# An HGRN2 and sliding-window trunk on eight cores: the bounds' exponential behind the first splits, and 14 warm-up matmuls

**Profile.** How to read it: one execution, slowest core, us unless ns; L and a number is a source line. 1 busy time by engine, 2 the same in 40 slices (tenths; PEclk the granted TensorE clock), 3 DMA queues, 4 the chain that set the end, 5 groups by cost and what they waited for, 6 DMA issues and landing times.

```text
span 676.9 us, 10953 instructions; the slowest of 8 cores (671.0 to 676.9 us)
## 1 busy us (share of the span) xinstructions
PE 654.2 (97%) x3454; PEld 541.9 (80%) x3454; DVE 465.8 (69%) x635; ACT 360.3 (53%) x521; POOL 123.4 (18%) x91
## 2 busy tenths in 40 slices
PE   6999999999999999999999999999999999998995
PEld 5888878887979878888677998888977867776773
DVE  4563467783742677766983777777777578888795
ACT  5542465554542565546543555555436586667771
POOL 1205530000352510002504000000006550000000
PEclk8999999999999999999999999999999999999988
DMA  7881489944540521247756998876733996999980
GB/s 209 270 224 62 139 191 108 178 142 125 157 156 31 159 91 64 93 155 211 222 185 174 274 290 254 245 230 192 222 115 94 245 316 181 323 317 350 317 313 31
DMA packets 35734, 129.53 MB, mean 191 GB/s; under 512 B 4080, under 2 KB 4288, under 8 KB 35680
## 3 DMA queue, kind: packets, MB, share of 16 engines
q1 hardware_dynamic: 32256, 116.73, 54.3%
q0 software_dynamic: 3008, 11.62, 10.1%
q10 hardware_dynamic: 416, 0.50, 0.3%
HBM read 124.50 MB, written 4.33 MB: 190 GB/s over the span
## 4 chain that ended last, share of the span: by engine, by line
PE 81%; DVE 6%; DMA 5%; issue 3%; ACT 2%; POOL 1%; SPq 1%; DVEq 0%; ACTq 0%; POOLq 0%
PE bank L588 13%; PE bank L590 13%; PE bank L589 13%; PE bank L1476 9%; DMA raw<-in_weights 5%; PE bank L1579 4%; PE bank L1477 4%; PE bank L1581 4%; PE bank L1580 4%; PE bank L725 4%; PE bank L726 2%; DVE WL L559 2%; PE bank L668 2%; PE bank L821 2%; DMA FH<-in_lb_logits 1%
## 5 line engine op out<-in xcount | busy, mean ns | idle before, releaser
L559 DVE TENSOR_TENSOR WL<-raw,WH 128x1024 fp32r<-128x1024 f32 x144 | 178.3, 1284 | 52.7 <-ACT WH L550 52.3
L550 ACT ACTIVATE WH<-raw 128x1024 fp32r<-128x1024 f32 x156 | 156.8, 1051 | 24.3 <-DMA raw<-in_weights 20.9
L588 PE MATMUL bank<-WH,XRH 128*128 128x512 f32 x224 | 90.1, 402 | 0.0
L589 PE MATMUL bank<-WL,XRH 128*128 128x512 f32 x224 | 88.8, 396 | 0.0
L590 PE MATMUL bank<-WH,XRL 128*128 128x512 f32 x224 | 88.7, 396 | 0.0
L1476 PE MATMUL bank<-XB,WH 128*128 128x416 f32 x288 | 87.3, 368 | 0.0
L588 PE MATMUL bank<-WH,XB 128*128 128x512 f32 (+1 forms) x200 | 81.7, 408 | 4.3 <-DVE WL L559 4.2
L559 DVE TENSOR_TENSOR XRL<-raw,XRH 128x1024 fp32r<-128x1024 f32 x28 | 39.2, 1407 | 59.5 <-ACT XRH L550 59.5
L590 PE MATMUL bank<-WH,XB 128*128 128x512 f32 (+1 forms) x200 | 79.5, 397 | 0.0
L589 PE MATMUL bank<-WL,XB 128*128 128x512 f32 (+1 forms) x200 | 79.4, 397 | 0.0
L1477 PE MATMUL bank<-XB,WL 128*128 128x208 f32 x288 | 74.3, 258 | 0.0
(11 more groups left out here) (236 smaller groups left out, 1188.6 us busy)
## 6 DMA issues: line engine op xcount, KB each, us to landing
raw<-in_weights SPq DMA_DIRECT2D x156, 512.0 KB, 6.7
raw<-in_hist SPq DMA_DIRECT2D x28, 512.0 KB, 4.3
bias_raw<-in_weights SPq DMA_DIRECT2D x15, 512.0 KB, 16.1
out_raw<-in_weights SPq DMA_DIRECT2D x8, 512.0 KB, 17.1
bias_scratch<-AO POOLq DMA_DIRECT2D x1, 3712.0 KB, 41.0
R<-in_weights SPq DMA_DIRECT2D x7, 512.0 KB, 15.1
side_raw<-in_weights SPq DMA_DIRECT2D x6, 512.0 KB, 14.5
gainB<-in_ln_gain POOLq DMA_DIRECT2D x4, 512.0 KB, 6.8
```

What stands on the lines that cost most here:

```text
L550: nc.scalar.activation(hi, raw_of(u), ACT.Copy).then_inc(hi_done, 1)
L559: nc.vector.tensor_tensor(lo, raw_of(u), hi.bitcast(F32), ALU.subtract)\
L588: nc.tensor.matmul(to, sh, wh, start=one, stop=False)
L589: nc.tensor.matmul(to, sh, wl, start=False, stop=False)
```

**Timings so far.**

- time, median of 3 runs: 684.09 us (683.24 to 685.83)
- the profiled execution: its own time: 679.74 us
- its span on the slowest core, core 1: 676.9 us
- spans of cores 0 to 7: 671.0, 676.9, 673.1, 676.9, 673.9, 671.3, 672.3, 672.1 us
- mean granted clock of the cores: 0.989 to 0.997
- TensorE busy: 654.2 us, 97% of the span
- VectorE, ScalarE, GpSimd busy: 69%, 53%, 18%
- load of the own tokens (512 KB), issue at 1.07 us to landing: 5.8 us
- TensorE busy between 60 and 110 us: 50.00 of 50 us
- TensorE's longest wait, 4.9 us: the first product, for a low part of weights
- logits on the chain of waits: 1.65 to 7.07 us

**Computes.**

```python
def hgrn2_mixer(x, w_in, lb, g_gain, w_out):
    q, f, i, g = jnp.split(x @ w_in, 4, axis=-1)
    q = jax.nn.silu(q) * (A_DK ** -0.5)
    fg = lb + (1.0 - lb) * jax.nn.sigmoid(f)          # lb: the bounds
    k = 1.0 - fg; v = i
    ...                                               # scan over blocks, decay exp(cumsum(log fg))
    o = rms_norm(o, g_gain) * jax.nn.silu(g)          # g: the output gates
    return o @ w_out

sm = jax.nn.softmax(lb_logits, axis=0)                # N_A = 1 row
lb_all = jnp.cumsum(sm, axis=0) - sm[0:1]

for layer in range(DEPTH):                            # DEPTH = 2, layer 0 is HGRN2, layer 1 attention
    mix = hgrn2_mixer(...) if layer < N_A else swa_sink_mixer(...)
    h = layer_norm(ALPHA * h + mix, ...)
    h = layer_norm(ALPHA * h + swiglu(h, w_ffn_in[layer], w_ffn_out[layer]), ...)
    ...                                               # after layer 0: shared keys and values
return h[:, N_META:]
```

**Patch.** The exponential, and the load of its function table, move behind the first eight splits; the table loaded first is that of Silu, and it is loaded again behind the exponential. On VectorE the subtraction of the logits stays ahead of the first low parts, and the other four operations move behind them. The warm-up has 14 matmuls where it had 9.

```diff
-START_WARM = 9
+START_WARM = 14
...
             act.wait_ge(pads, 1)
-            nc.scalar.activation(set_row[0:1, 2:3], tiny[0:1, 0:1], ACT.Exp)
+            nc.scalar.activation(set_row[0:1, 3:4], tiny[0:1, 0:1], ACT.Silu)
+            split_hi(act, "start")
             act.wait_ge(c_lb, 1)
             nc.scalar.activation(lrow[:, 3, :], lrow[:, 2, :], ACT.Exp).then_inc(c_lb, 1)
-            nc.scalar.activation(set_row[0:1, 3:4], tiny[0:1, 0:1], ACT.Silu)
-            split_hi(act, "start")
+            nc.scalar.activation(set_row[0:1, 2:3], tiny[0:1, 0:1], ACT.Silu)
...
         def lower_bound(dve):
-            dve.wait_ge(c_logit, 32)
-            nc.vector.tensor_tensor(lrow[:, 2, :], lrow[:, 0, :], lrow[:, 1, :], ALU.subtract).then_inc(c_lb, 1)
             dve.wait_ge(c_lb, 2)
...
         def mixer_vector(dve):
+            dve.wait_ge(c_logit, 32)
+            nc.vector.tensor_tensor(lrow[:, 2, :], lrow[:, 0, :], lrow[:, 1, :], ALU.subtract).then_inc(c_lb, 1)
+            split_lo(dve, "start")
             lower_bound(dve)
-            split_lo(dve, "start")
```

**Effect.** About level: a run takes 0.49% less time than it did.

| | before | after |
|---|---|---|
| time, median | 684.09 us (683.24 to 686.14, 7 runs) | 681.73 us (680.73 to 702.71, 7 runs) |
| ratio of the two, 95% interval | | 0.9951 (0.9932 to 0.9971) |
| the profiled execution: time, span of its slowest core | 679.74, 676.9 us | 680.73, 679.1 us |
| so, time less the slowest span | 2.84 us | 1.63 us |
| first product, median of the cores | 11.65 us | 10.75 us |

The change is faster by 2.4 us by the medians, and by 3.4 us (0.49%; 2.0 to 4.7 us) by the ratio, which leaves out runs in which one die took longer at a lower clock, as in the highest of after (702.71 us, 0.91). The two profiled executions can't be compared by their ends: the one of after ran its last 110 us at a lower clock on every core, the one of before did not. So the starts of the same matmuls are compared up to that point, and whole times over many runs.

A forecast was written before the change was run, and what follows sets the result against it. The prediction took TensorE's wait for data at the start as the bound where the change acts: 2.2 us gained, 0.4 us back, less on cores with early logits, net about 1.6 us, so 682.5 us, range 679.5 to 685.7.

The forecast's parts named there:

- two of its terms: At the start: 2.2 us gained as the first product's block ends earlier, and 0.4 us coming back behind the eighth split.
- Ten more warm-up passes at about 0.22 us fill the gap: TensorE's start: added passes fill the time before the product to about 10.3 us, with product starts near 11.5.
- Net about 1.6 us: Whole kernel: 2.2 us gained at the start, 0.4 us coming back, less gain on cores with early logits.
- The tokens' first split "some 2 us" earlier: ScalarE's start: tokens there at about 7.2 us, so the first split, before at 9.27, moves up some 2 us.
- Full clock at once in the first product: First product on TensorE: granted clock 1.00 at once, where its first 3.5 us ran at 0.51 before.
- The fourth weight unit as the limit of the first product, 2.2 us: First product, core 1: fourth unit, landing at 14.17 us, sets the block's end at about 17.9, not 20.1.
- 0.4 us lost to the 3.1 us of table loads and exponential: ScalarE before the gates: idle absorbs most of 3.1 us; the next three splits stay near 26.3, costing 0.4 us.
- A lead at the start lasts: Behind the start: TensorE works continuously through 110 us, so a lead gained there should mostly last.

**Why the forecast came out right, and what it left out.**

The kernel went from 684.09 to 681.73 us, ratio 0.9951 (0.9932 to 0.9971); the forecast was 682.5 us, range 679.5 to 685.7. The direction and the range held. The gain of 1.6 us that was forecast lies below the 2.0 to 4.7 us that the ratio gives. The gain has two parts, and the forecast had only the first; that this part came out near 1.6 us is in some measure luck, as two of its terms were too large and were taken one from the other.

- **Main cause: ScalarE's splits no longer wait for the logits and a table load.** With the order alone changed (exponential and table load behind the first eight splits) and 9 warm-ups, on a chip where it was timed beside the kernel before, the mean span of the slowest core (from its first to its last instruction) fell from 685.68 to 684.22 us, and with both parts of the change to 684.20: 1.5 us, with a standard error of 0.4 to 0.5. Cores 0 to 3, which had the higher clock there, give 0.8 us for the order and 1.3 for both, and on another chip the order with 24 idle waits behind 9 warm-ups gave 1.1 us (671.3 against 672.4 on the cores at full clock). A kernel with both parts but no table loads behind the splits had a slowest span of 685.59 us, for a reason that stays open, so slowest spans alone would be thin evidence. No run tells the wait for the logits from the table load.
- **Second cause, missed: the length of TensorE's program.** With 9 warm-ups the last 16 KB instruction fetch starts about 3 us behind the output's store and the time is 2.8 us above the slowest span; with 14 it comes some 14 us ahead of the end of the store and the time is 1.65 us above. That is 1.1 us, for either order. It was shown both ways: 24 waits that do nothing, in place of five matmuls, brought the closing (the time less the slowest span) to 1.62 to 1.72 us in all 12 runs; five matmuls fewer in a later stage, with all 14 at the start, brought it back to 2.8. The step that failed is "Ten more warm-up passes at about 0.22 us fill the gap": it priced the passes by the clock alone, and "Net about 1.6 us" was the net of the span, set against the measured time. Why a fetch behind the store makes the closing longer stays open. That the fetch belongs to TensorE's stream is inferred from these edits, all of them to TensorE's program. The Trainium skill, "Advanced Engine Details and Errata", section "ISA Cache", has instruction blocks of 16 KB, 256 instructions each; the traces agree with its size: the packets are of 16,384 bytes.
- **The tokens' first split "some 2 us" earlier.** It was 2.3 us by the medians of the cores (from 7.99 to 5.71 us), because the tokens had landed by 5.1 to 6.5 us in the trace after, not at 7.2 as forecast. The first product started at 10.75 us by the median, not 11.5, but this bought little: TensorE then idled 0.8 us on average for later weight units.
- **Full clock at once in the first product.** Right in the trace after: 1.00 between 12.9 and 16.4 us on all cores, where before seven of the eight showed 0.50 to 0.81. What it is worth in the span is not clear of the noise: the 14 warm-ups alone left the slowest span at 685.90 us against 685.68, standard error 0.7, though the queries (the product behind the gates') started 0.8 us earlier in the one trace. With the new order the queries start at 23.2 and 23.7 us on the mean of the cores in two traces with 9 warm-ups, and at 23.0 to 23.4 in four with 14. The Trainium skill, "TensorE: Matmul & The Clock Gate", section "Part 1: The HAM clock gate", has the same two levels, 1.2 and 2.4 GHz; here the product's matmuls started 0.43 us apart at a granted clock of 0.51 and 0.23 us apart at 1.00.
- **The fourth weight unit as the limit of the first product, 2.2 us.** Wrong in the unit on seven of eight cores, and too large. On core 1, from which the sum was made, TensorE's last wait was 1.23 us for the third unit: landed at about 13.3, its low part was ready at 15.7, and from 15.87 us the twelve matmuls of the third and fourth unit ran without a wait to about 18.7, not 17.9. The forecast took the third unit as there in time. The fourth unit's split began at 14.60 us, against the 14.17 that were assumed, and the queries started at 24.3 instead of 25.7: 1.4 us on that core, 1.6 by the medians. Landings are the limit, but no run moved them, so this is read from the traces and not tested.
- **0.4 us lost to the 3.1 us of table loads and exponential, now between ScalarE's eighth split and the gates.** Wrong, though small. With the table loads taken out the kernel was no faster (687.09 against 685.82 us), and with them in ScalarE still waited for TensorE ahead of the second gate, 1.95 us on core 5 and 0.40 on core 1. The 0.4 us was mis-sized because the three splits behind were held near 26.3 us, where they moved up to 25.08 with TensorE (core 5).
- **A lead at the start lasts.** Largely right: 1.6 us at 23 us, 1.4 at 209 us, 1.05 at 544 us by the medians of one trace each, and 1.5 in the slowest spans over many runs.

**What to carry to other kernels.**

At a start where data land one after another, let each engine's first instruction wait for the data and nothing else, and put side computations with their table loads where the engine already waits for another. When several loads follow one another, the one that limits is not always the last: work out for each when its part is ready and when the engine will ask for it. A change of a few instructions can move the measured time by a microsecond without any change in the span: compare the time less the slowest core's span first, and look for an instruction fetch behind the last store. Here 24 idle waits bought what five matmuls did, and five matmuls fewer lost it again.

**What the runs showed of the hardware.**

- The time less the slowest span is 1.62 to 1.72 us in all 42 runs of the kernels in whose trace the last 16 KB instruction fetch lies ahead of the output's store, and 1.8 to 3.4 us in the runs of the three kernels where it lies behind on most cores.
- A fuller clock does not always show in the span: the slowest span was 684.22 us with the order alone and 684.20 with the warm-up as well, at a mean granted clock of 0.96 and 0.98 between the first product and the queries; the error of this difference is some 0.6 us.
- In the last stage a lower clock costs less than its share: between 600 and 640 us TensorE made 158 matmuls at a granted clock of 0.81 and 156 at 1.00, where it was busy for 40.00 and 35.58 us; at full clock it waited there 4.4 us for low parts of weights, while the DMA engines were busy throughout, at 329 GB/s.
- The granted clock of the records stood at 1.00 in the warm-up, yet its passes started 0.35 us apart on average before (17 steps from 1.76 to 7.7 us, core 1), and the last ones of after 0.23 us (10 in 2.32 us on core 2): a granted clock of 1.00 in the records of the very start does not show that TensorE ran at full speed there.
